# A hybrid decoder step on eight cores: the order of the row norms, the SSM parameters and the first projection tiles

**Profiler page.** How to read it: one execution, slowest core, us unless ns; L and a number is a source line. 1 busy time by engine, 2 the same in 40 slices (tenths; PEclk the granted TensorE clock), 3 DMA queues, 4 the chain that set the end, 5 groups by cost and what they waited for, 6 DMA issues and landing times.

```text
span 1071.0 us, 16359 instructions; the slowest of 8 cores (1062.6 to 1071.0 us)
## 1 busy us (share of the span) xinstructions
PE 991.4 (93%) x6333; PEld 668.4 (62%) x6333; DVE 816.3 (76%) x1383; ACT 589.8 (55%) x843; POOL 150.2 (14%) x254
## 2 busy tenths in 40 slices
PE   0578989999999999999997999999999999999988
PEld 0235668888888885867885654455555555555543
DVE  7284486779998787787652578798888888888877
ACT  1141247777786756222223554477777777777762
POOL 3242322122222200012324200000000000000000
PEclk9985999999999999999997898799999999999998
DMA  8999999897898876855758999999999999999991
GB/s 270 333 331 325 297 340 300 273 326 272 290 297 304 274 278 224 248 190 159 231 206 264 307 336 329 343 314 339 331 331 339 323 342 329 329 340 325 341 332 72
DMA packets 88076, 314.17 MB, mean 293 GB/s; under 512 B 12008, under 2 KB 12472, under 8 KB 87152
## 3 DMA queue, kind: packets, MB, share of 16 engines
q1 hardware_dynamic: 54112, 191.61, 53.9%
q0 software_dynamic: 33568, 121.27, 34.4%
q10 hardware_dynamic: 320, 0.26, 0.1%
HBM read 311.72 MB, written 1.38 MB: 292 GB/s over the span
## 4 chain that ended last, share of the span: by engine, by line
PE 69%; DMA 15%; DVE 10%; ACT 3%; issue 2%; POOL 0%; ACTq 0%; DVEq 0%; POOLq 0%
PE psb L724 12%; PE psb L725 11%; PE psb L1369 9%; PE psb L1371 9%; PE psb L1370 9%; DMA adr<-ada 7%; PE psb L439 7%; DVE wlo L411 5%; DMA rawr<-wst 4%; ACT whi L405 2%; DMA rawx<-wst 2%; PE psb L939 2%; PE psb L1435 1%; PE psb L1041 1%; PE psb L1342 1%
## 5 line engine op out<-in xcount | busy, mean ns | idle before, releaser
L411 DVE TENSOR_TENSOR wlo<-raw,whi 128x1024 fp32r<-128x1024 f32 x95 | 115.3, 1221 | 58.7 <-ACT whi L405 56.2
L439 PE MATMUL psb<-adr,scT 128*32 128x512 f32 x768 | 107.8, 664 | 52.3 <-DMA adr<-ada 47.1
L424 POOL DMA_DIRECT2D adr<-ada x192 | 102.1, 538 | 368.9 <-PE psb L439 332.1
L405 ACT ACTIVATE whi<-raw 128x1024 fp32r<-128x1024 f32 x95 | 100.1, 1058 | 63.5 <-DMA raw<-wst 31.0
L411 DVE TENSOR_TENSOR wlo<-rawx,whi 128x1024 fp32r<-128x1024 f32 x100 | 117.9, 1221 | 10.2 <-ACT whi L405 10.0
L724 PE MATMUL psb<-xhi,whi 128*128 128x256 f32 x400 | 122.1, 305 | 0.0
L725 PE MATMUL psb<-xlo,whi 128*128 128x264 f32 x400 | 114.2, 286 | 0.0
L725 PE MATMUL psb<-xhi,whi 128*128 128x264 f32 x400 | 113.8, 285 | 0.0
L725 PE MATMUL psb<-xhi,wlo 128*128 128x264 f32 x400 | 113.8, 284 | 0.0
L724 PE MATMUL psb<-xhi,wlo 128*128 128x256 f32 x400 | 112.8, 282 | 0.0
L724 PE MATMUL psb<-xlo,whi 128*128 128x256 f32 x400 | 112.6, 282 | 0.0
(11 more groups left out here) (322 smaller groups left out, 1953.8 us busy)
## 6 DMA issues: line engine op xcount, KB each, us to landing
adr<-ada POOLq DMA_DIRECT2D x192, 512.0 KB, 10.0
rawx<-wst SPq DMA_DIRECT2D x100, 512.0 KB, 18.7
raw<-wst SPq DMA_DIRECT2D x95, 512.0 KB, 8.4
rawr<-wst SPq DMA_DIRECT2D x68, 512.0 KB, 18.2
rawp<-wst SPq DMA_DIRECT2D x36, 512.0 KB, 18.4
rawn<-wst SPq DMA_DIRECT2D x24, 512.0 KB, 18.3
rawm<-wst SPq DMA_DIRECT2D x24, 512.0 KB, 18.3
xrow<-x SPq DMA_DIRECT2D x4, 1024.0 KB, 18.6
```

The source lines that it names most:

```text
L405: nc.scalar.activation(whi[W_SLOT[g]][:, :], raw[RAW_SLOT[g]][:, :], ACT.Copy).then_inc(S("w_hi"), 1)
L411: nc.vector.tensor_tensor(wlo[W_SLOT[g]][:, :], raw[RAW_SLOT[g]][:, :], whi[W_SLOT[g]][:, :].bitcast(F32), ALU.subtract).then_inc(S("w_lo" ...
L424: e.dma_start(adr[ADA_SLOT[n]][:, :, :].rearrange("p k n -> p (k n)"), a["ada"][n]).then_inc(S(f"adr{ADA_SLOT[n]}"), 16)
L439: mm = nc.tensor.matmul(ps[4][32 * j:32 * j + 32, :], scT[:, k, c0:c0 + 32], adr[ADA_SLOT[n + j // 2]][:, j % 2, :], start=k < 4 and m <= ...
```

**Starting point.**

| what | before |
|---|---|
| time, median of 3 runs | 1075.09 us (1074.76 to 1075.2) |
| span of the profiled execution (slowest core) | 1071.0 us |
| spans of the 8 cores | 1062.6 to 1071.0 us |
| TensorE busy | 991.4 us (93%) |
| VectorE busy | 816.3 us (76%) |
| ScalarE busy | 589.8 us (55%) |
| HBM read | 311.72 MB |
| `adr<-ada` loads, issue to landing (median) | 10.0 us |

**Task.**

```python
mod = (silu(c) @ w_ada + b_ada)            # 2048 -> 6 x 2048, per sequence
shift1, scale1, gate1, shift2, scale2, gate2 = split(mod)
h = layer_norm(x) * (1 + scale1) + shift1
q, k, v, f_logit, u = split(h @ w_in)      # 2048 -> 3 x 1024 + 8 + 1024
logf = log_sigmoid(f_logit + b_f)
att = attend(q, k, v, logf)                # prompt rows causal; decode rows also over 16 cached pages,
                                           # whose logf is summed from the end (page sums)
lam = exp(a * dt), with a complex          # lambda of the SSM: exp, cos and sin of small arrays
ssm = s5(u, h0, lam, b, c, ...)            # state recurrence, then a gated linear unit
x = layer_norm(ALPHA * x + (1 + gate1) * (concat(att, ssm) @ w_o)) * ln1_g + ln1_b
h2 = layer_norm(x) * (1 + scale2) + shift2
y = layer_norm(ALPHA * x + (1 + gate2) * (relu(h2 @ w_up) ** 2 @ w_down)) * ln2_g + ln2_b
```

**Modification.** VectorE runs the five row norms first; the SSM's lambda follows in two parts (sizes, then angles); the page sums come after the first modulation group and live in other buffers, so the first weight split no longer waits for their store. The store itself is issued at load 48 instead of 40, and the forget gate, which writes one of these buffers, now waits for it. In a modulation group the low part of a chunk is computed right after the next chunk's modulation. The weight loads wait for the third row norm, and five small loads go behind the first three weight tiles. The first three chunk tiles (six half tiles) run on TensorE in quarters of four chunks, eight of them ahead of the last early modulation sum; later modulation calls are no longer placed in the first halves of slots 3 to 5.

```diff
 CPAD = 2 * ADA2 - 2
-EARLY_AT = [40, 46, 52]
...
     for slots, n, per in ((range(EARLY, Q0 - 1), 56, 2), (range(Q1 + 1, Q1 + 9), 8, 1)):
-        places = [(g, k8) for g in slots for k8 in (1, 3, 5, 7)]
+        places = [(g, k8) for g in slots for k8 in (1, 3, 5, 7) if g >= 2 * EARLY or k8 >= 5]
         at += [places[(i - i % per) * len(places) // n] for i in range(n)]
...
         badaT = const("badaT", [P, 2 * KC])
+        lp0 = pos[0]
         LP = const("LP", [P, len(EXPS), 3, GP])
+        lg0 = pos[0]
         lg = const("lg", [H, NR_])
...
         gtmp = [at(f"gtmp{i}", [P, 8, NST], R0 + 55296 + 2048 * i) for i in range(2)]
-        lfr = at("lfr", [PAGES, H, PAGE], W0 + 4096 * (NRAW + NW))
-        pre = at("pre", [PAGES, H, PAGE], W0 + 4096 * (NRAW + NW + 1))
+        lfr = at("lfr", [PAGES, H, PAGE], lp0)
+        pre = at("pre", [PAGES, H, PAGE], lg0)
...
             e.wait_ge(S("w_hi"), g + 1)
-            if g == 0:
-                e.wait_ge(S("dk_st"), 16)
             nc.vector.tensor_tensor(wlo[W_SLOT[g]][:, :], raw[RAW_SLOT[g]][:, :], whi[W_SLOT[g]][:, :].bitcast(F32),
...
             e.wait_ge(S("ada_m"), 2 * j + 2)
-            for k in range(4 * j, 4 * j + 4):
-                for i, cs in enumerate((slice(0, SEQ), slice(SEQ, NR_))):
-                    ins = nc.vector.tensor_scalar(xv[:, k, cs], xv[:, k, cs], modT[:, KC + k, i:i + 1],
-                                                  modT[:, k, i:i + 1], ALU.mult, ALU.add)
-                ins.then_inc(S("m_val"), 1)
-            for k in range(4 * j, 4 * j + 4):
-                e.wait_ge(S("m_hi"), k + 1)
-                nc.vector.tensor_tensor(xlo[:, k, :], xv[:, k, :], xhi[:, k, :].bitcast(F32),
-                                        ALU.subtract).then_inc(S("m_lo"), 1)
+            for x in range(5):
+                if x < 4:
+                    k = 4 * j + x
+                    for i, cs in enumerate((slice(0, SEQ), slice(SEQ, NR_))):
+                        ins = nc.vector.tensor_scalar(xv[:, k, cs], xv[:, k, cs], modT[:, KC + k, i:i + 1],
+                                                      modT[:, k, i:i + 1], ALU.mult, ALU.add)
+                    ins.then_inc(S("m_val"), 1)
+                if x >= 1:
+                    k = 4 * j + x - 1
+                    e.wait_ge(S("m_hi"), k + 1)
+                    nc.vector.tensor_tensor(xlo[:, k, :], xv[:, k, :], xhi[:, k, :].bitcast(F32),
+                                            ALU.subtract).then_inc(S("m_lo"), 1)
...
-        def ssm_lambda(e, own):
+        def ssm_sizes(e, own):
...
             exp_to(own, MAG, ARD)
+
+        def ssm_angles(own):
+
             RED, K0 = ARD, EN
...
-        def proj_mm(e, c, s, between):
+        def proj_mm(e, c, s, between, k8s=range(8)):
             b, g = proj_bank(c), tile_slot(c, s)
-            if s == 0 and c > 2:
+            if s == 0 and c > 2 and k8s[0] == 0:
                 tile_out(e, c - 2)
...
             w_ready(e, g)
-            for k8 in range(8):
+            for k8 in k8s:
                 k = 8 * s + k8
...
             e.wait_ge(S("small_in"), 80)
+            e.wait_ge(S("dk_st"), 16)
             s0, s1 = proj_src(c)
...
                 e.dma_start(xbuf(t)[0:XROWS[t], :], a["x"][t * P:t * P + XROWS[t], :]).then_inc(S(f"xu_in{t}"), 16)
-            e.dma_start(braw[:, :, :, :], a["braw"]).then_inc(S("small_in"), 16)
-            e.dma_start(dsk[:, :], a["dsk"]).then_inc(S("small_in"), 16)
-            e.dma_start(bglu[:, :, :], a["bglu"]).then_inc(S("small_in"), 16)
-            e.dma_start(bfc[:, :], a["bf"]).then_inc(S("small_in"), 16)
-            e.dma_start(h0[:, :, :], a["h0"]).then_inc(S("small_in"), 16)
+            e.wait_ge(S("x_n"), 3)
             for g in range(NSLOT):
                 w_load(e, g)
+                if g == 2:
+                    e.dma_start(braw[:, :, :, :], a["braw"]).then_inc(S("small_in"), 16)
+                    e.dma_start(dsk[:, :], a["dsk"]).then_inc(S("small_in"), 16)
+                    e.dma_start(bglu[:, :, :], a["bglu"]).then_inc(S("small_in"), 16)
+                    e.dma_start(bfc[:, :], a["bf"]).then_inc(S("small_in"), 16)
+                    e.dma_start(h0[:, :, :], a["h0"]).then_inc(S("small_in"), 16)
                 if g == Q1 + 4:
...
             for n in range(NADR + NADR1, NADA):
-                if n == 40:
+                if n == 48:
                     e.wait_ge(S("D_pre"), 1)
...
             nc.scalar.activation(scT[:, :, CPAD:CPAD + 2], cT[:, :, :], ACT.Silu).then_inc(S("silu"), 1)
-            for t in range(5):
-                norm_std(e, t)
-                if t == 2:
-                    ada_part(e, 0)
-                if t in (2, 3):
-                    keep_rows(e, t - 2)
-                if t == 3:
-                    ada_part(e, 1)
-            for t in range(2, 5):
-                keep_rows(e, t)
+            norm_std(e, 0)
+            norm_std(e, 1)
+            keep_rows(e, 0)
+            norm_std(e, 2)
+            norm_std(e, 3)
+            keep_rows(e, 1)
+            norm_std(e, 4)
+            ada_part(e, 0)
+            keep_rows(e, 2)
+            keep_rows(e, 3)
+            keep_rows(e, 4)
+            w_high(e, 0)
+            w_high(e, 1)
+            ada_part(e, 1)
+            modulate_high(e, 0)
+            w_high(e, 2)
             ada_part(e, 2)
-            modulate_high(e, 0)
             ada_part(e, 3)
             modulate_high(e, 1)
-            w_high(e, 0)
             ada_part(e, 4)
-            w_high(e, 1)
-            w_high(e, 2)
+            w_high(e, 3)
+            w_high(e, 4)
             ada_part(e, 5)
             modulate_high(e, 2)
+            w_high(e, 5)
             ada_part(e, 6)
-            w_high(e, EARLY)
             ada_part(e, 7)
             modulate_high(e, 3)
-            for g in range(EARLY + 1, 2 * EARLY):
-                w_high(e, g)
             for n in range(NB3):
...
                         ada_mm(e, 8 * ADA1 + 2 * i)
-            turned = 0
-            for n in range(0, 8 * ADA1, 2):
-                ada_mm(e, n)
-                if n % 8 == 4 and n >= 8:
-                    ada_sum(e, n // 8 - 1)
-                if n in (10, 12, 16, 18, 20):
-                    turn_rows(e, turned)
-                    turned += 1
-                if n == 28:
-                    e.wait_ge(S("totl"), 1)
-                    nc.tensor.matmul(ps[7][0:PAGES, 0:H], later, totl[:, :], start=True, stop=True).then_inc(
-                        S("offs"), 1)
-                if n == 36:
-                    gain_spread(e)
-                if n in EARLY_AT:
-                    proj_mm(e, EARLY_AT.index(n), 0, between)
-            ada_sum(e, ADA1 - 1)
-            for c, half in TILES[EARLY:]:
+            def ada_calls(*cs):
+                for c in cs:
+                    ada_mm(e, 2 * c)
+
+            def part(c, q):
+                proj_mm(e, c, q // 2, between, range(4 * (q % 2), 4 * (q % 2) + 4))
+
+            ada_calls(0)
+            turn_rows(e, 0)
+            ada_calls(1)
+            turn_rows(e, 1)
+            ada_calls(2, 3)
+            turn_rows(e, 2)
+            ada_sum(e, 0)
+            ada_calls(4)
+            turn_rows(e, 3)
+            turn_rows(e, 4)
+            ada_calls(5, 6, 7)
+            ada_sum(e, 1)
+            ada_calls(8)
+            part(0, 0)
+            ada_calls(9)
+            e.wait_ge(S("totl"), 1)
+            nc.tensor.matmul(ps[7][0:PAGES, 0:H], later, totl[:, :], start=True, stop=True).then_inc(S("offs"), 1)
+            ada_calls(10, 11)
+            ada_sum(e, 2)
+            part(1, 0)
+            ada_calls(12)
+            gain_spread(e)
+            ada_calls(13, 14, 15)
+            ada_sum(e, 3)
+            ada_calls(16, 17)
+            part(0, 1)
+            ada_calls(18, 19)
+            ada_sum(e, 4)
+            part(1, 1)
+            ada_calls(20)
+            part(2, 0)
+            ada_calls(21, 22, 23)
+            ada_sum(e, 5)
+            ada_calls(24)
+            part(2, 1)
+            ada_calls(25)
+            part(0, 2)
+            ada_calls(26, 27)
+            ada_sum(e, 6)
+            part(1, 2)
+            ada_calls(28, 29, 30, 31)
+            ada_sum(e, 7)
+            part(2, 2)
+            for c in range(EARLY):
+                part(c, 3)
+            for c, half in TILES[2 * EARLY:]:
                 proj_mm(e, c, half, between)
...
             own(V.memset(scT[:, :, :], 0.0))
-            e.wait_ge(S("cons_in"), 16)
-            ssm_lambda(e, own)
-            norm_rows(e, own, 0)
-            norm_rows(e, own, 1)
-            norm_rows(e, own, 2)
+            for t in range(5):
+                norm_rows(e, own, t)
+            ssm_sizes(e, own)
             own(V.tensor_scalar(badaT[:, KC:], badaT[:, KC:], 1.0, None, ALU.add))
             ada_bias(e, 0)
-            norm_rows(e, own, 3)
-            norm_rows(e, own, 4)
+            ssm_angles(own)
+            w_low(e, 0)
```

(18 more changed lines are left out.)

**Forecast.** It took DMA to bound the first 160 us. About 8 us from an earlier last sum plus 5.9 us of quarters gave about 14 us at slot 6; less about a third, 9.5 us remained: 1065.5 us, between 1058.5 and 1073.5.

**Effect.** The kernel now needs 1.1% more time.

The changed kernel took 1091.36 us (median of 14 runs), the kernel before 1076.2 us beside it. The ratio is 1.0106, with a 95% interval from 1.0078 to 1.0133: slower by 1.1%. Medians here take in every run; a ratio leaves out the runs that the chip itself slowed. In either kernel a pair of neighbouring cores often has a lower mean granted clock than the others and ends later.

What follows compares the result with a forecast made beforehand.

Steps and rivals of the forecast that it cites:

- The stage up to the last sum is bound by DMA: First 160 us: DMA sets the pace, engines busy all the time at 328 GB/s from 75 to 100 us.
- Row norms first free the modulation, so the first quarter starts 30 to 40 us earlier: Row tile 3's norm waits behind a modulation bias; freed, modulation and first quarter start some 30 to 40 us earlier.
- The last sum comes 8 us earlier, at the DMA's pace: Last early modulation sum, at 137.7 us before, was to come about 8 us earlier, paced by DMA.
- the count of 40 MB: Early loads: 33.5 MB for 32 modulation calls, about 40 with x, three weight tiles, small inputs; 122 us at 328 GB/s.
- Two more quarters lie ahead of the sum, 5.9 us, and they are gained: Ahead of the last early sum: eight quarters instead of six, 2 x 2.95 = 5.9 us gained.
- Two later modulation calls go behind slot 5 and this only eases the DMA: Two later calls move behind slot 5, which only eases DMA: 2 MB, some 6 us of it.
- A gain made early lasts to the end: TensorE's lead by 205 us should last to the end, as later loads are gated by TensorE's progress.
- The strongest way to the other side: In-order VectorE and ScalarE hold up a bias; TensorE waits, DMA idles, calls end 4 us later: 1079 us; slower overall 0.09.

Runs made afterwards that it cites:

- the second (1.0067): The unedited changed kernel run again against the kernel before, on another chip: 1084.89 us beside 1079.0, ratio 1.0067, interval 1.0032 to 1.0102.

**Why the prediction was wrong.**

The prediction said 1065.5 us, faster by about 9.5 us. The measured ratio is 1.0106, slower; on cores at the usual clock, those outside a pair below 0.933 of the full clock, the spans grew by 4 to 8 us, depending on the chip.

**Main cause.** Two things where the last early modulation sum leads into slot 6, the first half of the fourth chunk tile. VectorE does 20.9 us of work in a row behind that sum (142.96 to 163.83 us: modulation 5.7, powers of lambda 11.1, u out of PSUM), and slot 6 waits for it; so the work that the change took away from TensorE there bought little. And the sum itself came later, 142.0 us against 136.5 on one chip. Its last modulation call started 4.2 us later, with three more weight tiles moved among the modulation loads (1.57 MB, 4.8 us at 330 GB/s as an estimate), and from there to the sum it took 1.3 us more at a lower TensorE clock. With the powers of lambda alone moved into time in which VectorE was idle, the changed kernel fell from 1093.63 to 1086.25 us on one chip, where the kernel before took 1088.06; the mean span of the cores at the usual clock fell by 8.6 us, to 4.6 us under the kernel before. With two weight tiles held back as well, on another chip, the mean span fell from 1075.0 to 1063.1 us, where the kernel before had 1068.4.

Point by point:

- *The stage up to the last sum is bound by DMA.* Right for the changed kernel: the share was 0.99 to 1.01 from 25 to 145 us on core 0 (before, it fell to 0.87 from 100 to 115 us). That is why extra bytes there cost time.
- *Row norms first free the modulation, so the first quarter starts 30 to 40 us earlier.* Right and more: 55.6 us instead of 102.4.
- *The last sum comes 8 us earlier, at the DMA's pace.* This step failed, in its size and its sign: 5.5 to 6.2 us later. The DMA had little time to give: before, its share of core 0 lay below 0.96 only in the first 12.5 us, where it still does, and from 100 to 115 us, where 0.87 left 2 us. And the count of 40 MB took in three weight tiles, where 43.1 MB had come in by that sum before and 45.5 MB after. The quarters need six tiles before that sum, and the splits of the early ones release loads for slots 6 and 7, so eight were on their way by 124 us. The kernel before had asked for five. With two tiles held back the last early call started 2.6 to 3.1 us earlier (compared across chips) and the sum came at 138.4 us instead of about 142. The clock did the rest: from the start of that call to the sum it took 4.0 to 4.2 us instead of 2.7, at a granted clock of 0.50 after waits for loads. The prediction priced all of TensorE's work at the full clock.
- *Two more quarters lie ahead of the sum, 5.9 us, and they are gained.* This step failed too. They did lie ahead of it, and four calls less lay behind it (3.8 us), so TensorE had 9.7 us less to do from the sum to the first SSM input matmul, in the middle of slot 6. The time from one to the other fell only from 31.5 to 26.7 us (168.0 less 136.5 and 168.7 less 142.0). With the powers away it is 19.7 us (160.1 less 140.4). Of the 26.7 us TensorE is idle for 3.9, against 1.4 before, and works for 8.4 us at the clock of 0.50, against 2.4 before, of which half is lost: by this estimate 5.5 of the 9.7 us went there. VectorE's order was named in the prediction only as a risk ahead of the sum. Before, TensorE had three half tiles and six later calls to do beside VectorE's chain and did not wait for u on the cores looked at (3 and 6); the change took away this cover. With halves in place of quarters and the later calls in their old places the mean span was 1070.4 us on a chip where the kernel before had 1068.3, against 1074.1 to 1075.3 of the changed kernel on other chips: the quarters, together with the new places of the later calls, lost time as they stood.
- *Two later modulation calls go behind slot 5 and this only eases the DMA.* It was four up to the middle of slot 6, mis-sized by half, and the rest held: with eight calls done again by that point, TensorE waited up to 2.69 us for a load, and the kernel took 1097.04 us beside 1093.63, with the usual cores within 1 us.
- *A gain made early lasts to the end.* Right, for the loss as well: on one chip 6.2 us at the first q matmul, behind the k and u tiles, and 6.6 us at the end; with the powers of lambda early and two weight tiles held, 10.0 us gained there and 11.9 at the end, against the changed kernel.
- *The strongest way to the other side* was an order of VectorE that starves the ring of loads ahead of the sum, at 1079 us. The time went to this side, by another way: the DMA did not idle ahead of the sum (0.99 to 1.01). That the kernel was slower is therefore no hit of this rival.

The advice of the Trainium skill in "Perfetto Trace Analysis", section "Optimization Strategies", to work on the engine that keeps the matmul engine waiting, held here: the engine was VectorE, which is busy for only 75% of the span; relieving it of 11.1 us of work there brought the first SSM input matmul from 168.8 to 160.1 us.

Two things stay open. The kernel before makes the powers in the same place; what it would gain from making them early was not tried. And the first comparison (1.0106) is worse than the second (1.0067) and than the cores at the usual clock show: part of it is pairs of cores at a low clock. Both kernels have them. On the two chips where both kernels have clocks on record, 9 of 40 pairs were below 0.933 in the changed kernel and 26 of 100 in the kernel before, so it was not more frequent there; on the first chip (17 of 56 pairs in the changed kernel) this stays open.

**What to carry to other kernels.**

Before work is taken from behind an event on one engine, list what every other engine has to do between that event and the next one that the first engine needs: the longest of these chains is the gain's limit, and an engine that idles for 14 us ahead of the event should do its independent work there. In a stage bound by DMA, count not only the bytes that the reordered work needs, but also those that it lets loose by freeing buffers early; a load for later can be held on a wait until the urgent ones are through. And look at the granted clock behind each long wait of TensorE: work moved to such a place can take up to twice its time (here 1.94 us instead of 1.06).

**What the runs showed of the hardware.**

Cores 0 and 1 of the changed kernel held a granted clock of 0.81 with TensorE fully busy, while cores 2 and 3 of the same die had 1.00 in the same stretch. Windows of core 0 and then of core 3:

```profile
220.00:235.00 15.00, 15.00 (x106) 10.95 (x105) 9.85 (x22) 9.54 (x19) 3.15 (x7) 0.81 0.91 297
```

```profile
220.00:235.00 15.00, 15.00 (x122) 11.66 (x121) 10.61 (x25) 9.66 (x19) 4.00 (x8) 1.00 0.98 323
```

TensorE's lower level of 0.50 showed too: behind waits for loads the eight matmuls of a modulation call took 1.94 us instead of 1.06.

For the pair at 0.81, the same 15 us hold 106 matmuls against 122. From 175 to 250 us cores 0 and 1 stayed at 0.81, and core 0's first q matmul came at 419.6 us, 16.2 us behind the mean of cores 2 to 7. The Trainium skill, "TensorE: Matmul & The Clock Gate", section "Seeing it yourself", tells of a current limit that takes the whole die to 13/16 of the clock, which is 0.81, once three cores run dense matmuls. The figure agrees. That it is the whole die does not, in this stretch: all cores of the die ran dense matmuls, only one pair was at 0.81, and the measurement decides.
